# One five-bank PSUM ring for VectorE, and a new order of routing, ScalarE and scatter work, in a hybrid attention, pooling and expert block

### What does this kernel compute?

```python
h = rmsnorm(x, norm1_g)
q, k, v, u = split(h @ w_in)                     # 512, 128, 128, 512
o_attn = windowed_gqa(q, k, v, sink_logits)      # |t-s| <= 128, ALiBi, a sink logit per head
o_pool = pool_mixer(u)                           # centred means over 2, 4, 8, 16 tokens, minus u
gates = sigmoid(h @ w_gate + b_gate)
x = x + (gates_A * (o_attn @ w_bA) + gates_B * (o_pool @ w_bB)) @ w_out
h2 = rmsnorm(x, norm2_g)
s = einsum(h2 @ w_query, sub_keys)               # 8 heads, 2 sets of 128 scores each
# per head: top 16 of each set, top 16 of the 256 pair sums -> 16 of 16384 experts, softmax gate
x = x + sum(gate * gelu(h2 . U[e]) * V[e])       # 128 experts for each token
out = rmsnorm(x, norm_final_g)
```

### Which lines change?

- The two logit banks and the three other banks that DVE empties become one ring of five, and the logits are in its order. The heads of the two key groups alternate (0, 4, 1, 5, ...), so neighbouring logit matmuls use different halves of the partitions. In `weigh` the loops over `b` and `odd` change places.
- Pooling takes its own 128 rows and 16 edge rows in place of three blocks of 128: two matmuls a group for three.
- The first projection weights come in two halves, and live in another region, so that the logit inputs of tile 0 are loaded while the first block still runs.
- DVE's routes run one route (24 steps) earlier against the loop, `soften` comes after 8 steps in place of 36, and the tenth step of the loop goes away. In the tail, `gate_experts` of the first five chunks moves from steps 9 to 49 to steps 52 to 92, the v ring opens after the routes, and the first eight `add_dense` move into the first group.
- ACT empties mT before it waits for the third exponential of a step, and divides before the first.
- The scatter has a list for its order of tiles, and `cell` has room for all 16 routes, without a wait for an earlier scatter.

```diff
+        win_sb = region2[:, 6144:6144 + KC * 1280].rearrange("p (k n) -> p k n", k=KC)
...
-        uw = take(3 * PW).rearrange("p (b n) -> p b n", b=3)
+        uw = take(PW)
+        uw_edge = take(PW)
...
                         if part == 0:
+                            sp.dma_start(win_sb[:, 0:4, at:at + n],
+                                         w_in[0:4 * P, at:at + n].rearrange("(k p) n -> p k n", p=P)
+                                         ).then_inc(win_first, 16)
+                            sp.dma_start(win_sb[:, 4:8, at:at + n],
+                                         w_in[4 * P:8 * P, at:at + n].rearrange("(k p) n -> p k n", p=P)
+                                         ).then_inc(win_in[part], 16)
                             load_fold(0)
...
+                        if t == TILES - 4:
+                            sp.wait_ge(pads_out, 6 * 16)
+                            for stored in (qT_out, kT_out, v_out, u_out):
+                                sp.wait_ge(stored, 16 * 2)
+                            load_logit_inputs(sp, 0)
+                            load_values(sp, 0)
...
-                    by_dve.filled(sp, TILES - 1, 0)
-                    load_logit_inputs(sp, 0)
-                    load_values(sp, 0)
...
-        CELLS = 8
+        CELLS = FIRST
+        SCATTER_TILES = (0, 0, 0, 0, 0, 1, 0, 1, 0, 1, 2, 1, 2, 1, 2, 1, 2, 3, 2, 3, 2, 3, 1, 3, 2, 3, 0, 3, 1, 3, 2, 3)
...
-        cell = take(CELLS * CK, U32).rearrange("p (r n) -> p r n", r=CELLS)
...
-            for kind, t, c in (("h2T", i - 2, 0), ("h2T", i - 2, 1), ("key", i - 2, 0),
+            for kind, t, c in (("h2T", i - 2, 0), ("h2T", i - 2, 1), *(("logit", i, n) for n in range(QH)),
+                               ("key", i - 2, 0),
...
-                    if kind in ("gate", "out", "branch"):
+                    if kind in ("gate", "out", "branch", "logit"):
...
-        logits = Ring(psum[0:2], sem("logits_full"), sem("logits_free"), QH)
-        b_dve = Ring(psum[2:5], sem("b_dve_full"), sem("b_dve_free"), 3)
+        b_dve = Ring(psum[0:5], sem("b_dve_full"), sem("b_dve_free"), 5)
         turns = Ring(psum[5:8], sem("turns_full"), sem("turns_free"), 3)
         EXPS = QH + 1
+        LOGIT_HEADS = (0, 4, 1, 5, 2, 6, 3, 7)
...
-                heads = sorted((t * 4 + hd, t, hd) for t in range(DENSE) for hd in range(PEER_HEADS))
-                for _, t, hd in heads:
+                for place, t in enumerate(SCATTER_TILES):
+                    hd = SCATTER_TILES[:place].count(t)
...
+                    for n, hd in enumerate(LOGIT_HEADS):
                         g, c = divmod(hd, 4)
                         half = slice(g * HEAD_DIM, (g + 1) * HEAD_DIM)
-                        bank = logits.claim(pe, t, hd)
+                        bank = b_dve.claim(pe, 0, bank_at["logit", t, n])
                         nc.tensor.matmul(bank[:, 0:CW], mix_qT[half, c, :],
                                          kw[half, :, :].rearrange("p b n -> p (b n)"), start=True, stop=True
-                                         ).then_inc(logits.full, 1)
+                                         ).then_inc(b_dve.full, 1)
...
                     for g in range(GROUPS):
-                        for b in range(3):
-                            last = nc.tensor.matmul(bank[:, g * P:(g + 1) * P], uw[:, b, g * P:(g + 1) * P],
-                                                    band_sb[:, b, g, :], start=(b == 0), stop=(b == 2))
+                        part = slice(g * P, (g + 1) * P)
+                        nc.tensor.matmul(bank[:, part], uw[:, part], band_sb[:, 0, g, :], start=True, stop=False)
+                        last = nc.tensor.matmul(bank[:, part], uw_edge[0:2 * REACH, part],
+                                                band_sb[0:2 * REACH, 1, g, :], start=False, stop=True)
...
-                        for odd in range(2):
-                            for b in range(3):
+                        for b in range(3):
+                            for odd in range(2):
...
-                def probs_turned(t, r):
+                def probs_turned(t):
                     for hd in range(QH):
-                        if hd == 4:
-                            weigh_experts(r)
...
                 turns.open(act)
                 for i in range(TILES + 2):
                     now, before, routed = i < TILES, 1 <= i <= TILES, i >= 2
-                    r = CHUNKS * (i - 2) - 2
-                    weigh_experts(r - 1)
+                    r = CHUNKS * (i - 2) - 1
                     if routed:
                         h2_turned(i - 2)
                     if before:
                         open_gates(i - 1)
+                    if i <= TILES:
+                        weigh_experts(r - 1)
                     if now:
                         attend(i)
                     if routed:
                         score(i - 2, 0)
-                        weigh_experts(r)
+                    if now:
+                        divide(i)
+                    weigh_experts(r)
+                    if routed:
                         score(i - 2, 1)
                     if now:
-                        divide(i)
-                        probs_turned(i, r + 1)
+                        probs_turned(i)
+                    if i <= TILES:
+                        weigh_experts(r + 1)
+                    if now:
                         branch_input(i, "pool", opT)
                         branch_input(i, "attn", oT)
-                    else:
-                        weigh_experts(r + 1)
+                    if i > TILES:
+                        weigh_experts(ROUTES - 4)
                     if routed:
                         score(i - 2, 2)
+                    if before:
+                        output(i - 1)
                     if i <= TILES:
                         weigh_experts(r + 2)
                     if before:
-                        output(i - 1)
                         measure(i - 1)
                     if routed:
                         score(i - 2, 3)
+                    if i == TILES:
+                        weigh_experts(r + 3)
                 u_ring.open(act)
+                weigh_experts(ROUTES - 3)
                 expert_gelu(0)
                 expert_gelu(1)
-                weigh_experts(ROUTES - 4)
+                weigh_experts(ROUTES - 2)
                 expert_gelu(2)
                 expert_gelu(3)
-                weigh_experts(ROUTES - 3)
+                weigh_experts(ROUTES - 1)
                 expert_gelu(4)
-                weigh_experts(ROUTES - 2)
-                weigh_experts(ROUTES - 1)
...
-                            if r >= CELLS:
-                                t, c = divmod(r - CELLS, CHUNKS)
-                                dve.wait_ge(scattered[t], 16 * CK * (c + 1))
...
-                        route_step(CHUNKS * (i - 2) - 2 + s // STEPS, s % STEPS)
+                        route_step(CHUNKS * (i - 2) - 1 + s // STEPS, s % STEPS)
...
-                logits.open(dve)
                 b_dve.open(dve)
                 dve.sem_inc(rows_used, RING)
-                for i in range(TILES + 2):
+                for i in range(TILES + 1):
                     now, before = i < TILES, 1 <= i <= TILES
                     if now:
                         attend(i)
-                    route(i, 0, 16)
+                    route(i, 0, 8)
+                    if now:
+                        soften(i)
                     for c in range(2):
                         for b in range(2):
                             if before:
                                 branch(i - 1, c, b)
-                            route(i, 16 + 5 * (2 * c + b), 21 + 5 * (2 * c + b))
-                    if i > TILES:
-                        route(i, 36, 2 * STEPS)
-                        break
-                    if now:
-                        soften(i)
-                    route(i, 36, 50)
+                            route(i, 8 + 4 * (2 * c + b), 12 + 4 * (2 * c + b))
+                    route(i, 24, 42)
                     if now:
                         gate(i, 2)
-                    route(i, 50, 66)
+                    route(i, 42, 60)
                     if now:
                         gate(i, 3)
-                    route(i, 66, 80)
+                    route(i, 60, 84)
                     if now:
                         gate(i, 0)
-                    route(i, 80, 85)
+                    route(i, 84, 90)
                     if before:
                         output(i - 1, 0)
-                    route(i, 85, 89)
+                    route(i, 90, 93)
                     if before:
                         output(i - 1, 1)
-                    route(i, 89, 94)
+                    route(i, 93, 96)
                     if before:
                         norm(i - 1)
-                    route(i, 94, 96)
                     if now:
                         gate(i, 1)
+                route(TILES, 96, 120)
```

(84 more changed lines are left out.)

### What does the profiler show before the change?

How to read it: one execution, slowest core, us unless ns; L and a number is a source line. 1 busy time by engine, 2 the same in 40 slices (tenths; PEclk the granted TensorE clock), 3 DMA queues, 4 the chain that set the end, 5 groups by cost and what they waited for, 6 DMA issues and landing times.

```text
span 2952.2 us, 23794 instructions
## 1 busy us (share of the span) xinstructions
PE 2791.4 (95%) x7224; PEld 1301.2 (44%) x7224; DVE 2239.1 (76%) x4371; ACT 548.9 (19%) x1496; POOL 1365.8 (46%) x1083
## 2 busy tenths in 40 slices
PE   6998998989889979899999999999999999999996
PEld 4654444444444434344444444444444444444442
DVE  0002258898988788888888888888888788888888
ACT  2223312212222112111111211111111111111112
POOL 1110006677777765144544454544445454445453
PEclk9998999999999989999999999999999999999998
DMA  8999776856868668499999999999999999999997
GB/s 312 350 382 334 245 248 196 269 171 207 254 194 270 188 229 307 179 402 393 411 419 404 419 415 416 413 397 415 408 418 407 414 416 414 399 412 413 415 401 277
DMA packets 343295, 1006.24 MB, mean 341 GB/s; under 512 B 34880, under 2 KB 207040, under 8 KB 258048
## 3 DMA queue, kind: packets, MB, share of 16 engines
q0 software_dynamic: 94496, 555.81, 46.5%
q1 hardware_dynamic: 232160, 415.35, 39.7%
q10 hardware_dynamic: 16512, 33.55, 2.9%
HBM read 939.61 MB, written 65.01 MB: 340 GB/s over the span
## 4 chain that ended last, share of the span: by engine, by line
PE 46%; POOL 16%; DMA 16%; DVE 12%; issue 9%; ACT 1%; SPq 0%; DVEq 0%; POOLq 0%; ACTq 0%
PE bank L945 17%; PE bank L958 16%; POOL expert_gate_scratch L814 14%; DMA region<-in_peer_uv,chosen 13%; PE bank L409 4%; PE bank L937 3%; DVE region L1395 3%; DVE region L1380 2%; POOL region L829 1%; DVE region L1424 1%; DMA expert_gate_scratch<-region 1%; DMA region<-in_w_in 1%; PE bank L927 1%; PE bank L888 1%; PE bank L908 1%
## 5 line engine op out<-in xcount | busy, mean ns | idle before, releaser
L829 POOL DMA_INDIRECT region<-in_peer_uv,chosen x512 | 826.3, 1614 | 934.9 <-DVE region L1395 786.4
L945 PE MATMUL bank<-region 128*128 128x512 f32 x2048 | 890.0, 595 | 14.1 <-ACT region L1082 13.3
L958 PE MATMUL bank<-region 128*128 128x512 f32 x2048 | 884.4, 592 | 2.9 <-DVE region L1412 2.9
L1380 DVE CUSTOM_DVE_ANT_0 region<-region 128x1024 f32<-128x1024 f32 x512 | 612.2, 1219 | 163.9 <-DMA region<-in_peer_uv,chosen 163.8
L814 POOL DMA_INDIRECT expert_gate_scratch<-region x512 | 509.6, 995 | 436.0 <-DVE region L1346 227.5
L1395 DVE SCALAR_TENSOR_TENSOR region<-region,coef 128x1024 f32<-128x1024 f32 x512 | 655.7, 1281 | 9.2
L945 PEld LDWEIGHTS bank<-region 128*128 128x128 f32 x2048 | 390.4, 191 | 508.7 <-issue 490.4
L958 PEld LDWEIGHTS bank<-region 128*128 128x128 f32 x2048 | 389.0, 190 | 493.0 <-issue 489.0
L1074 ACT ACTIVATE gelu<-dots 128x2 f32<-128x2 f32 x256 | 52.1, 204 | 1325.9 <-DVE dots L1380 1325.8
L937 PE MATMUL bank<-region 128*128 128x512 f32 x512 | 227.7, 598 | 5.3 <-issue 5.3
L927 PE MATMUL bank<-region 128*128 128x512 f32 x512 | 225.8, 595 | 3.1 <-ACT region L1047 3.1
(11 more groups left out here) (137 smaller groups left out, 1748.3 us busy)
## 6 DMA issues: line engine op xcount, KB each, us to landing
region<-in_w_gate SPq DMA_DIRECT2D x64, 1024.0 KB
region<-key_weight_scratch SPq DMA_DIRECT2D x64, 1024.0 KB
region<-in_peer_v SPq DMA_DIRECT2D x64, 1024.0 KB, 10.3
region<-in_peer_u_t SPq DMA_DIRECT2D x64, 1024.0 KB, 14.5
expert_gate_scratch<-region ACTq DMA_DIRECT2D x8, 4096.0 KB, 21.9
region<-in_w_out SPq DMA_DIRECT2D x32, 1024.0 KB
region<-expert_gate_scratch SPq DMA_DIRECT2D x128, 256.0 KB, 14.8
region<-in_bias_table SPq DMA_DIRECT2D x8, 1536.0 KB, 9.3
```

What stands on the lines that cost most here:

```text
L829: pool.indirect_dma_start(rows_uv[:, n % RING, :], None, peer_uv[:, :], bass.IndirectOffsetOnAxis(chosen[:, n:n + 1], 0)).then_inc(rows_in ...
L945: last = nc.tensor.matmul(bank[:, 0:DT], u_rows[c % NU][:, k, :], h2T_dense[:, k, :], start=(k == 0), stop=(k == KC - 1))
L958: last = nc.tensor.matmul(bank[:, :], a_rows[c % NA][:, t * P:(t + 1) * P], v_rows[c % NV][:, half * BANK:(half + 1) * BANK], start=(q == ...
L1380: nc.vector.tensor_tensor_reduce(out=row, in0=row, in1=h2_now[s % 2], scale=1.0, scalar=0.0, op0=ALU.mult, op1=ALU.add, accum_out=dots[:, ...
```

### How fast was the old version?

| | before |
|---|---|
| median of 3 runs | 2957.44 us |
| lowest | 2952.58 us |
| profiled execution: its own time / span | 2953.99 us / 2952.2 us |
| PE busy | 2791.4 us (95%) |
| DVE busy | 2239.1 us (76%) |
| POOL busy | 1365.8 us (46%) |
| ACT busy | 548.9 us (19%) |
| DMA | 1006.24 MB, mean 341 GB/s |
| granted TensorE clock, mean | 0.976 |

### What happened to the run time?

The edit saved 0.59% of the run time.

| | before | after |
|---|---|---|
| median of 5 runs | 2952.58 us | 2932.69 us |
| lowest | 2948.0 us | 2927.28 us |
| ratio of the times, 95% interval | | 0.9941, 0.9922 to 0.9959 |
| profiled execution, span | 2952.2 us | 2925.5 us |
| PE busy | 2791.4 us | 2764.4 us |

What follows compares the result with a forecast made beforehand. PE is full from about 1236 us, so the end follows expert_v's start, led by POOL's scatter: scatter about 50 us earlier, second expert_v at 1210 in place of 1253, 43 us off 2957, given as 2912 us; range 2875 to 2940.

Steps and rivals of the forecast that it cites:

- TensorE is full from the experts on, so the end follows the start of `expert_v`: Expert phase, from about 1236 us: PE is full and nothing there shrinks, so the end follows when expert_v can start.
- The scatter leads up to that start: Before expert_v: POOL's scatter starts about 50 us earlier, ends near 1090 to 1110 us, and expert_v(0) starts near 1155.
- The forecast's last subtraction: Total: second expert_v at 1210 in place of 1253, 43 us off 2957, given as 2912 us.
- VectorE's own load as the pace: Last routes: if DVE's load sets the pace, they end near 1230 us and the time is 2990 us, over 1% up.
- 9 us from the logit inputs of tile 0: Start of the kernel: logit inputs of tile 0 come early, which takes 9 us off.
- 15 us from shorter matmuls and the split weights before the first scatter: Before the first scatter: split first weights, shorter pooling and paired logit matmuls may give 15 us.
- 25 us from the route ahead: Loop: routing runs one route ahead, an estimated 25 us, a quarter of a loop step of about 100.
- A late v ring exposes `expert_v(0)`: After the last route: the v ring opens only then, so expert_v(0) is exposed; four expert_u and itself take 55 us.
- TensorE is spared waits for ScalarE: Loop: ACT no longer holds mT back behind an exponential, sparing PE some waits, off the scatter's path; no size given.

### Why was the prediction wrong in size?

The main cause of the measured outcome: the time up to the first `expert_v` is set by VectorE's program and not by the scatter. The change moved one of its 32 routes into the steps from 220 to 440 us, where VectorE had been waiting for TensorE (73 us of work became 97), and so ended its routes and started the dense experts sooner. With the routes alone put back by one, the kernel took 2954.36 us, 22 us more and no better than before the change, so without this shift there is no gain. The other parts did bring TensorE to the last border of its loop (the transposes of the last h2) sooner (1094.4 us with the routes put back, 1116.6 before the change), but the v ring, opened only after the last route, then held `expert_v(0)` until 1199.6 us, where the kernel before started it at 1183.1. In the changed kernel this late opening costs about 12 us: with the ring opened within the routes it took 2921.86 us. What the other parts are worth with an early opening and without the shift, no run shows.

- **TensorE is full from the experts on, so the end follows the start of `expert_v`.** Right. The second `expert_v` came 20 us sooner (1233.3 us for 1253.4), and most of the profile's 27 us are there.
- **The scatter leads up to that start: it ends near 1090 to 1110 us, and 49 us later `expert_v(0)` starts, at 1155 us.** This is the step that failed. The scatter did end at 1109 us, 51 us sooner. But the start came 67 us after it, at 1176 us, since VectorE was still in its routes. With half of the scatter left out the time was 2931.02 us, the same; in the kernel before, half of the scatter was worth 7 us, from two short waits. The chain of waits of before ran through POOL because at the very end the gate rows were what VectorE had waited for last, for 6 us. Behind those 6 us stood VectorE's own routes, of nearly the same length. (The forecast's last subtraction has a slip of 2 us as well: 43 us off 2957 are 2914, not 2912.)
- **VectorE's own load as the pace.** VectorE's load was named as the way to a slower kernel, with its routes ending near 1230 us and 2990 us in all. The mechanism was the right one, but not its consequence: VectorE's routes ended at 1176 us. A loop step of 118.4 us holds 106 us of VectorE's work, 3 us of waits for TensorE and the rest in small gaps between its 323 instructions; with 92 us of its work left out over the loop (the comparisons of a route's experts with earlier ones), the step fell to 98.9 us, the length of a step in which TensorE is full, and the time to 2886.08 us.
- **9 us from the logit inputs of tile 0.** Too much: with only the early load and the split first weights, the kernel before gained 3 us (2945.64 us, ratio 0.9990). The load of 9 us had run mostly beside the end of the first block and the wait for VectorE to open the banks; without it VectorE's first logit came 1.9 us sooner. In the changed kernel the first row maximum did come 9.8 us sooner (225.9 us for 235.7), mostly because its first logit matmuls took 4.5 us in place of 11.0.
- **15 us from shorter matmuls and the split weights before the first scatter, 25 us from the route ahead.** With the 9 us of the load these made 50 us; the first scatter started 32 us earlier (402 us for 435). The route gave 16 of them in place of 25, as with the routes put back by one the first scatter started at 418 us; the rest gave 16 to 17 in place of 24. TensorE's steps began 9 to 10 us earlier by 441 us, which is about what the first row maximum had gained: a step with TensorE full only shrank from 99.9 to 98.9 us. The shorter pooling was not shorter: its two matmuls a group took 3.3 us a tile where three had taken 2.8.
- **A late v ring exposes `expert_v(0)`.** Right, and 55 us for four `expert_u` and it were 57. Against the kernel before, which worked on through this stretch with small waits, this gave back 20 of the 27 us by which TensorE left the loop sooner (it left at 1120.4 us for 1147.8, and reached `expert_v(0)` 7 us sooner); before, though, it still had waits behind that point, which made it 20 us again at the second `expert_v`.
- **TensorE is spared waits for ScalarE.** True and worth little. Its waits of 23.5 us for mT became 5.6, and in their place it waited 55.5 us for VectorE's norm at the borders of the steps. Here a wait that went on an engine off the path came back at the next thing it needed.

### What carries over to other kernels?

When a chain of waits runs through a long queue on one engine, look at how long the wait was that put it there: the second longest path may be a few microseconds behind, and cutting the first gives only that difference (here 7 us for half of a scatter of over 700 us). An in-order engine that carries both small urgent work and a long backlog should take the backlog into stretches in which it waits for another engine; one route moved there was worth 22 us here, with the rest of the change in place. And a ring, a semaphore or a buffer is to be opened where it becomes free, not behind the work that happens to stand next in the program: that cost 12 us here.

### What did the runs show of the hardware?

- Two logit matmuls that use different halves of the partitions run together. TensorE's timeline at the second loop step, before (heads in order) and after (key groups alternate), for the same 16 matmuls of 64x384:

```profile
279.92 6.30 PE L846 MATMUL bank<-region 64*128 64x384 f32 x16
```

```profile
273.74 3.47 PE L866 MATMUL bank<-region 64*128 64x384 f32 x16
```

The eight heads take 3.47 us in place of 6.30, 1.8 times as fast, with the same shapes and the same data. Not all of this is the pairing. In order, two matmuls start 0.32 us apart at best, so 16 of them would take about 5.2 us (an estimate from this spacing); the rest of the 6.30 us is the wait for VectorE in a ring of two banks, which is five after. The pairing itself shows in the starts: after, the first matmuls of the two key groups start 7 ns apart, and both are over in the 0.59 us that one of them took before:

```profile
273.74 0.59 PE L866 MATMUL bank<-region 64*128 64x384 f32 x2
```

The Trainium skill, "TensorE: Matmul & The Clock Gate", "Part 3: Packing small matmuls — row/col tiling", says that matmuls on distinct row groups run at the same time in the array. By that rule a pair would take little more than one of them, and the trace agrees.

- Pooling with two matmuls a group is slower than with three. In a stretch where TensorE has nothing to wait for, the 24 matmuls of 128 rows take 2.8 us up to the next ones (before), and the 16 that alternate between 128 rows and 16 edge rows take 3.3 us (after):

```profile
309.97 2.92 PE L865 MATMUL bank<-region 128*128 128x128 f32 x24
312.73 7.03 PE L937 MATMUL bank<-region 128*128 128x512 f32 x16
```

```profile
300.96 0.46 PE L885 MATMUL bank<-region 128*128 128x128 f32 x2
...
304.25 7.13 PE L958 MATMUL bank<-region 128*128 128x512 f32 x16
```

That is 0.21 us for each of the alternating ones and 0.115 us for each of the others, and a matmul on 16 rows is no shorter than one on 128: it takes 270 ns at least (median 372) against 275 (median 311). Fewer rows save memory and transfers here, and no time. Whether matmuls of 16 rows in a row would start closer together, no run shows.

- POOL's 512 indirect scatters took 1003 ns each after and 995 before, with some 0.30 us of issue between two, while VectorE was busy for about 90% of the long steps.
